# The last token tile of a two-layer decoder trunk: two output blocks scaled by ScalarE and added by accumulating transfers

**Trace summary.** One profiled execution on the slowest core, in us unless ns is written; L12 is line 12 of the kernel. 1 busy time (PEld: TensorE's weight loads), 2 busy tenths in 40 slices (PEclk: granted clock), 3 DMA queues, 4 the chain that ended last, 5 costly groups with the idle time before them and its releaser, 6 DMA issues.

```text
span 1305.3 us, 17063 instructions
## 1 busy us (share of the span) xinstructions
PE 1294.6 (99%) x7006; PEld 1128.1 (86%) x7006; DVE 1021.5 (78%) x988; ACT 529.3 (41%) x596; POOL 142.3 (11%) x129
## 2 busy tenths in 40 slices
PE   9999999999999999999999999999999999999997
PEld 7888888888888888888888889999999999888886
DVE  6489999999965645444975899957888888899788
ACT  6521223212231212223555657654444444455452
POOL 0000000000006700000000110101213332000000
PEclk9999999999999999999999999999999999999999
DMA  9737677667567888852685576864444434663157
GB/s 316 237 83 207 162 225 227 195 179 203 161 193 213 258 270 278 248 198 82 242 307 195 179 205 212 282 186 120 114 122 128 134 111 166 254 246 141 57 201 258
DMA packets 260085, 254.39 MB, mean 195 GB/s; under 512 B 5488, under 2 KB 212464, under 8 KB 255024
## 3 DMA queue, kind: packets, MB, share of 16 engines
q1 hardware_dynamic: 253984, 243.03, 59.2%
q10 hardware_dynamic: 4512, 5.42, 1.3%
q0 software_dynamic: 1520, 4.98, 1.0%
HBM read 214.87 MB, written 38.54 MB: 194 GB/s over the span
## 4 chain that ended last, share of the span: by engine, by line
PE 95%; DVE 3%; DMA 1%; issue 1%; ACT 0%; SPq 0%; DVEq 0%; ACTq 0%
PE bank L1034 31%; PE bank L1038 31%; PE bank L1036 31%; DVE w_lo L2106 1%; DVE rows L2560 1%; PE bank L1070 1%; DMA scratch<-o_out 0%; DMA rows<-x_t 0%; DVE rows L2185 0%; DVE scratch L2138 0%; DVE rows L2192 0%; DVE rows L2177 0%; DVE raw L2138 0%; ACT w_hi L1476 0%; ACT h_hi L1470 0%
## 5 line engine op out<-in xcount | busy, mean ns | idle before, releaser
L1034 PE MATMUL bank<-h_hi,w_hi 128*128 128x512 f32 (+1 forms) x1472 | 519.2, 353 | 0.4 <-DVE w_lo L1901 0.3
L1036 PE MATMUL bank<-h_lo,w_hi 128*128 128x512 f32 (+1 forms) x1472 | 518.7, 352 | 0.0
L1038 PE MATMUL bank<-h_hi,w_lo 128*128 128x512 f32 (+1 forms) x1472 | 518.6, 352 | 0.0
L1034 PEld LDWEIGHTS bank<-h_hi,w_hi 128*128 128x128 f32 x1472 | 278.7, 189 | 38.6 <-issue 0.5
L1038 PEld LDWEIGHTS bank<-h_hi,w_lo 128*128 128x128 f32 x1472 | 278.6, 189 | 37.6
L1036 PEld LDWEIGHTS bank<-h_lo,w_hi 128*128 128x128 f32 x1472 | 278.7, 189 | 37.4
L1034 PE MATMUL bank<-w_hi,h_hi 128*128 128x512 f32 x448 | 174.5, 389 | 0.0
L1038 PE MATMUL bank<-w_hi,h_lo 128*128 128x512 f32 x448 | 174.3, 389 | 0.0
L1036 PE MATMUL bank<-w_lo,h_hi 128*128 128x512 f32 x448 | 174.3, 389 | 0.0
L1853 DVE TENSOR_TENSOR w_lo<-raw,w_hi 128x2048 fp32r<-128x2048 f32 x60 | 147.8, 2464 | 32.7 <-ACT w_hi L1365 31.6
L1365 ACT ACTIVATE w_hi<-raw 128x2048 fp32r<-128x2048 f32 x60 | 114.0, 1910 | 89.7 <-PE bank L1038 64.3
(11 more groups left out here) (183 smaller groups left out, 1483.7 us busy)
## 6 DMA issues: line engine op xcount, KB each, us to landing
raw<-e_in SPq DMA_DIRECT2D x52, 1024.0 KB, 5.9
scratch<-e_out SPq DMA_DIRECT2D x17, 1024.0 KB, 7.5
scratch<-o_in SPq DMA_DIRECT2D x24, 512.0 KB, 7.3
pair_sums<-scratch SPq DMA_DIRECT2D x24, 512.0 KB, 6.5
spare<-e_out SPq DMA_DIRECT2D x12, 1024.0 KB, 7.7
rows<-o_in SPq DMA_DIRECT2D x24, 512.0 KB, 4.2
spare<-o_out SPq DMA_DIRECT2D x12, 1024.0 KB, 6.5
raw<-o_in SPq DMA_DIRECT2D x22, 512.0 KB, 4.2
```

The costliest lines, as they stand in the source:

```text
L1034: nc.tensor.matmul(dst, w[0], m[0], start=first, stop=False, skip_group_check=goes_on)
L1036: nc.tensor.matmul(dst, w[0], m[1], start=False, stop=False, skip_group_check=goes_on)
L1038: return nc.tensor.matmul(dst, w[1], m[0], start=False, stop=last, skip_group_check=goes_on)
```

**Old kernel.**

- time, median of 3 runs: 1308.6 us (1306.57 to 1309.03)
- the profiled execution's own time: 1307.42 us
- its span: 1305.3 us
- granted TensorE clock, mean over the span: 0.999
- PE busy: 1294.6 us (99%)
- DVE (VectorE) busy: 1021.5 us (78%)
- ACT (ScalarE) busy: 529.3 us (41%)
- POOL (GpSimd) busy: 142.3 us (11%)
- chain that ended last: PE 95%, DVE 3%, DMA 1%, issue 1%

**Reference program.**

```python
def _rmsnorm(x, g):
    xf = x.astype(jnp.float32)
    r = lax.rsqrt(jnp.mean(xf * xf, axis=-1, keepdims=True) + EPS)
    return (xf * r).astype(x.dtype) * g

def _odd_mixer(h, w_in, c_w, c_b, c_scale, w_out):
    p = h @ w_in
    v, z = jnp.split(p, 2, axis=-1)
    pooled = _causal_pool_means(v) - v
    ...
    return (y * jax.nn.silu(z)) @ w_out

# second layer:
h = _rmsnorm(x, o_norm_pre[i])
y = _odd_mixer(h, o_w_in[i], o_c_w[i], o_c_b[i], o_c_scale[i], o_w_out[i])
x = x + _rmsnorm(y, o_norm_post[i])
```

**Patch.** Once the last residual load is issued, SyncE also issues a copy of the second half of the last tile's residual, from `x_mid` to its place in `out`, DRAM to DRAM. ScalarE multiplies the two C22 blocks of the last tile by `rstd` in place, once their gain is applied, and GpSimd issues for each a transfer that adds the block to what stands in `out`. VectorE and SyncE's stores keep the two C21 blocks. The semaphore of two early loads is merged into one, which frees one of the semaphores that the change needs.

```diff
--- before.py
+++ after.py
@@ -281,6 +281,9 @@
         mid_stored = sem("mid_stored")
         last_mid_stored = sem("last_mid_stored")
         out_stored = sem("out_stored")
+        out_seeded = sem("out_seeded")
+        out_summed = sem("out_summed")
+        out_scaled = sem("out_scaled")
         consts_set = sem("consts_set")
         pool_done = sem("pool_done")
         raw_loaded = [sem(f"raw_loaded{s}") for s in range(RAW)]
@@ -314,7 +317,8 @@
         t_summed = sem("t_summed")
         t_hi_ready = sem("t_hi_ready")
         t_lo_ready = sem("t_lo_ready")
-        early_loaded = {kind: sem(f"early_loaded{kind}") for kind in (X11, S1, X12, X22)}
+        early_loaded = {kind: sem(f"early_loaded{kind}") for kind in (X11, S1, X12)}
+        early_loaded[X22] = early_loaded[S1]
         early_summed = sem("early_summed")
         early_stored = sem("early_stored")
         half_loaded = {name: [sem(f"half_loaded_{name}_{n}") for n in range(2)]
@@ -900,6 +904,7 @@
                     sp.wait_ge(piece_added, added(1, 25))
                 sp.dma_start(mid_resid[t], x_mid[t * P:(t + 1) * P, :])\
                     .then_inc(resid_loaded[t], 16)
+            sp.dma_start(out[(TT - 1) * P:, NH:], x_mid[(TT - 1) * P:, NH:]).then_inc(out_seeded, 16)
             for t in range(TT):
                 row = out[t * P:(t + 1) * P, :]
                 first, second = (C11, C12) if t < 2 else (C21, C22)
@@ -910,13 +915,12 @@
                                      .rearrange("p (k c) -> p k c", c=HALF), c_half(c, t % 2))\
                             .then_inc(out_stored, 16)
                 else:
-                    for n, c in enumerate((first, second)):
-                        for nb in range(2):
-                            sp.wait_ge(out_ready, 2 * t + 2 * n + nb + 1)
-                            sp.dma_start(row[:, n * NH + nb * T:n * NH + (nb + 1) * T]
-                                         .rearrange("p (k c) -> p k c", c=HALF),
-                                         c_block(c, nb, 1)).then_inc(out_stored, 16)
-            sp.wait_ge(out_stored, 16 * (2 * (TT - 1) + 4))
+                    for nb in range(2):
+                        sp.wait_ge(out_ready, 2 * t + nb + 1)
+                        sp.dma_start(row[:, nb * T:(nb + 1) * T]
+                                     .rearrange("p (k c) -> p k c", c=HALF),
+                                     c_block(first, nb, 1)).then_inc(out_stored, 16)
+            sp.wait_ge(out_stored, 16 * (2 * (TT - 1) + 2))
 
 
         @block.gpsimd
@@ -1022,6 +1026,13 @@
                     store_silu(j)
 
             powers(POST1, TT)
+            pool.wait_ge(out_seeded, 16)
+            for nb in range(2):
+                pool.wait_ge(out_scaled, nb + 1)
+                pool.dma_start(out[(TT - 1) * P:, NH + nb * T:NH + (nb + 1) * T]
+                               .rearrange("p (k c) -> p k c", c=HALF), c_block(C22, nb, 1),
+                               accum_op=ALU.add).then_inc(out_summed, 16)
+            pool.wait_ge(out_summed, 32)
 
 
         @block.tensor
@@ -1834,6 +1845,12 @@
             c_squares(1, C22, 1, c22_ready, 10)
             last_squares(1, 0)
             last_squares(1, 1)
+            act.wait_ge(c_gained, 8 + 6)
+            act.wait_ge(rstd_ready, SETS)
+            for nb in range(2):
+                nc.scalar.activation(c_block(C22, nb, 1), c_block(C22, nb, 1), ACT.Identity,
+                                     bias=0.0, scale=rstd[:, SETS - 1:SETS])\
+                    .then_inc(out_scaled, 1)
 
 
         @block.vector
@@ -1950,8 +1967,7 @@
 
                 i = c - EARLY_FROM
                 if 0 <= i < AHEAD:
-                    dve.wait_ge(early_loaded[S1], 16 * (i + 1))
-                    dve.wait_ge(early_loaded[X22], 16 * (i + 1))
+                    dve.wait_ge(early_loaded[S1], 32 * (i + 1))
                     nc.vector.tensor_tensor(early_sum[S1], early[S1], early[X22], ALU.add)\
                         .then_inc(early_summed, 1)
                     dve.wait_ge(early_loaded[X11], 16 * (i + 1))
@@ -2625,9 +2641,8 @@
                                     ALU.add).then_inc(mean_squared, 1)
             last_gain(1, 1, 1)
             can_finish(t)
-            for n, c in enumerate((C21, C22)):
-                for nb in range(2):
-                    finished(t, c_block(c, nb, 1), n * NH + nb * T, 10)
+            for nb in range(2):
+                finished(t, c_block(C21, nb, 1), nb * T, 10)
 
 
 # ---- launch: one core; inputs and outputs as the reference has them ----
```

**Effect.** Change in run time: +0.41%.

The changed kernel took 1312.79 us (median, 1312.65 to 1313.76) against 1308.22 us before, 4.6 us more by the medians. The ratio estimated from all runs is 1.0041 with a 95% interval of 1.0030 to 1.0051: slower, by 5.4 us (3.9 to 6.7). The profiled execution took 1313.76 us at a span of 1311.9.

What follows compares the result with a forecast made beforehand. The prediction took the end to be bound by VectorE's four blocks and their last store, not TensorE; both new branches would end about 1.3 us earlier, less about 1 us for the addition, giving 1308.3 us, between 1306.2 and 1311.0.

Steps and rivals of the forecast that it cites:

- TensorE doesn't bound the end: Last stretch of the span: after TensorE's last product, rstd is done at 1299.31 us and VectorE finishes four blocks until 1302.15.
- the early copy is off the path: Sync queue: the half-megabyte copy stands behind the last residual load and ahead of stores that wait for VectorE until 1285.
- VectorE's branch ends earlier: End of span: with two blocks fewer on VectorE, its last store leaves at about 1300.8 and lands at 1303.5, not 1304.9.
- ScalarE and GpSimd end at about the same time as VectorE's branch if the addition is free: End of span: ScalarE scales blocks by about 1299.9 and 1300.5; GpSimd's transfers land between 1302.8 and 1303.6, with cost-free additions.
- forecast gain of 1.3 us: End of span: with additions that cost nothing, both branches end about 1.3 us before the present last store, a tenth of a per cent.
- about 1 us covers the addition: GpSimd's transfers: about 1 us of the 1.3 allowed for reading the output as well as writing it, in 1 KB pieces.
- "1 KB pieces": GpSimd's accumulating transfers: moving 1 KB pieces named as a risk, within the allowance of about 1 us.
- The strongest way to a slower result: GpSimd's accumulating transfers: each lands in some 7 us instead of 3, one behind the other; end near 1308.5, time about 1311.8.

**Why the prediction was wrong.**

The change made the kernel slower, 1312.79 us against 1308.22 (0.41% by the estimated ratio, 0.35% by these two medians), where no visible difference was forecast, with 1308.3 us as the likeliest time and 1311.0 as the upper bound. The main cause is the pair of accumulating transfers at the very end of the program. In the profiled executions the tail, which is the time from the end of the last `rstd` (the last tile's normalising factor) to the end of the span, grew from 5.99 to 11.52 us. Of these 5.53 us, 0.5 come from the new path even with plain stores in place of the additions, 2.8 from the addition, and 2.2 from a wait between the two transfers. The two large parts:

- **The wait for room, 2.2 to 2.9 us.** The second accumulating transfer was not prepared until the first had landed: GpSimd stood still for 3.75 us between them. With the memory reserved for its descriptors raised from 1024 to 1536 bytes per partition the gap vanished and the time fell to 1309.88 us (ratio to the kernel before 1.0020); with the tiles moved alike and the memory left at 1024 the gap was 3.64 us and the time 1312.20 (ratio 1.0040). Two transfers of half the size, the other half of the columns left out, were prepared one right behind the other at 1024 bytes. Counted by the tails, the memory is worth 11.52 - 9.28 = 2.2 us; by the ratios 0.21%, 2.7 us; by the times 2.9. The Trainium skill, "DMA: Bandwidth & Descriptors", section "SWDGE vs HWDGE vs iDMA", says that GpSimd builds descriptors into rings in a reserved part of SBUF. That a bigger reserve alone ended the wait agrees with it.
- **The accumulation itself, 2.8 us.** With plain stores of the same two blocks from the same queue, the residual left out, the kernel took 1307.03 us (ratio 0.9998). The kernel with enough room for its descriptors but with the addition took 2.85 us more, and its tail was 9.28 against 6.48 us. One accumulating transfer of 256 KB alone took 4.9 us from issue to landing, of which GpSimd's preparation was 1.29; a plain one took 3.3, of which 0.75.

Point by point:

- **That TensorE doesn't bound the end, and that the early copy is off the path: right.** The copy left at 1283.3 and landed at 1292.3, ahead of the last `rstd` at 1300.38, and the kernel that kept only the copy and the merged semaphore took 1307.33 us, ratio 0.9999.
- **That VectorE's branch ends earlier: right.** With two blocks instead of four on VectorE, SyncE's last store landed 4.0 us after `rstd` (1304.4 - 1300.38); the forecast had 1303.5 - 1299.31 = 4.2, and it had been 5.6 before the change.
- **That ScalarE and GpSimd end at about the same time as VectorE's branch if the addition is free: wrong by 1.3 us.** The forecast let the second transfer land 4.3 us after `rstd`. With plain stores it landed about 5.6 us after it (1300.86 + 3.3 - 1298.52). A ScalarE pass took up to 0.72 us, not the 0.60 of the square; GpSimd's transfer began 0.77 us after ScalarE's first block was done (1299.34 to 1300.11), a hand-over that the forecast put at nothing, where SyncE's store had begun 0.03 us after VectorE's (1300.16 to 1300.19); the two preparations stand one behind the other; and landing took 3.3 us, not 2.3 to 3.1. So the forecast gain of 1.3 us was not there to be given away: the tail with plain stores was 6.48 us against 5.99 before, and in time that kernel can't be told from the one before (ratio 0.9998).
- **That about 1 us covers the addition: wrong, and this is the step that failed.** The landing of plain stores from this queue (2.3 and 3.1 us) stood for that of accumulating ones, with 1 us allowed on top. The addition cost 2.8 us with the transfers overlapped, and 2.2 to 2.9 more because they couldn't overlap, a wait that stood in no term of the sum. So where the forecast had 1.3 us won less 1 us for the addition, the tails show 0.5 us lost even without it and 5.0 more with it. No accumulating transfer existed in the kernel before, so no row of it gave a price. The "1 KB pieces" that the forecast named as a risk were no price either: with the same pieces a plain store of the block made 80 packets, the accumulating transfer 272, which only the runs after showed.
- **The strongest way to a slower result: right in shape, wrong in its sum.** It was put as two transfers one behind the other, some 7 us each, ending near 1308.5, and 1311.8 us. Two landings of 7 us one behind the other from 1299.9 would end near 1313.9, so the sum does not come out of its own terms. They did go one behind the other, but at 4.7 and 4.2 us each with 0.3 us between landing and the next start, and the time was 1312.79; that 1311.8 came so near is luck. Slower by over 0.2% was given a chance of 0.15. What made them go one behind the other, the small descriptor memory, stands in the launch code (1024 bytes), and was not weighed.

The estimate that a page gives would have pointed the same wrong way. The Trainium skill, "DMA: Bandwidth & Descriptors", section "Anatomy of one DMA — SWDGE (gpsimd) path", fits 2.0 us plus bytes over 436 GB/s to a transfer from GpSimd, which gives an estimate of 2.6 us for 256 KB. The plain stores here took 3.3 and the accumulating one, alone, 4.9; the measurement decides.

What was not tried: how much memory between 1024 and 1536 bytes suffices, and whether it is the read of the output or the larger number of packets that makes an accumulating transfer slow; that cause stays open.

**What to carry to other kernels.**

A transfer that adds to its destination is not a store with a small surcharge: at the end of this program, where nothing hides it, it took 4.9 us alone against 2.7 for SyncE's plain store of the same size. That difference of 2.2 us alone is more than the 1.4 us of VectorE work that moving two blocks saved. Before putting two of them behind each other on GpSimd, look at the memory reserved for its descriptors. Here the sign that it was too small was an idle gap with the releaser "issue" that lasted until the first transfer had landed, and the proof was a run with more memory. When a change moves the last store of a program, compare hand-over, issue and landing of the new path with those of the old one first; here they outweighed what the engines saved ahead of them.

**What the runs showed of the hardware.**

- Accumulating transfers of two 128x512 float32 blocks made 544 packets for 0.52 MB, so about 1 KB each; plain stores of the same blocks from the same queue made 160.
- With 1024 bytes per partition for descriptors, two accumulating transfers of 272 packets were not in flight together (gap 3.75 and 3.64 us in two kernels), two of 144 were; with 1536 bytes two of 272 were.
- Two overlapping accumulating transfers landed 4.8 and 6.0 us after issue, one alone 4.9; so the overlap saved 2.2 us of tail, less than the whole gap of 3.75.
- GpSimd began its first transfer of the tail 0.63 to 0.81 us after the ScalarE pass that released it (six kernels); SyncE began a store 0.03 us after VectorE's block.
